# Two factors ahead of their convolution, one projection ahead of a transpose step, and GpSimd held back at a convolution's end

## The chip, the core and the metric

The kernel runs on one core of a Trainium2 chip. The metric is the device time of one execution in microseconds. TensorE (PE in the profile) multiplies, VectorE (DVE) and ScalarE (ACT) work on its results, GpSimd (POOL) prepares weights, and SyncE (SP) issues most transfers. The engines run their own queues in order and meet at semaphores. Work between the matrix products is held in SBUF and in eight PSUM banks.

## The reference

The input is 512 tokens of 1024 features, float32. A first block has two layers: a Mamba-2 mixer with a feed-forward network, and a Conformer convolution module with one. A second block has a feed-forward network, a mixer with two attentions and another feed-forward network. The change concerns the Mamba-2 mixer and the convolution module:

```python
zxbcdt = u @ w_in                                   # z 2048, x 2048, B 4x128, C 4x128, dt 32
xbc = silu(causal_depthwise_conv(xbc, conv_w, conv_b))      # 4 taps
y = ssd_chunked(xs * dt, dt * a, bm, cm)            # 4 chunks of 128 tokens, 4 groups of 8 heads
y = gated_group_rmsnorm(y + xs * d_skip, z, gate_norm)      # rms over each group's 512 features
return y @ w_out
...
h = a * sigmoid(g)                                  # a, g = (u @ w_pw1 + b_pw1) in halves
h = causal_depthwise_conv(h, dw_w, dw_b)            # 31 taps
h = silu(layernorm(h, ln_g, ln_b))
return h @ w_pw2 + b_pw2
```

## The kernel before, in words

**Layout and products.** Features lie on partitions, 128 at a time, the 512 tokens along the row. Each float32 factor is split into a high and a low part, and a product of a 128x128 weight tile with a 128x512 activation is three matmuls: high by high (line 528), low activation by high weight (529), high activation by low weight (530). A projection column from 1024 features is 24 of them (eight tiles). The helper is `linear`.

**Weights.** Eight tiles are a chunk. SyncE loads a chunk into one of two `raw` slots when the chunk two before is split; ScalarE (line 998) or GpSimd (`tensor_copy`, line 2288) rounds the high part into one of four `WH` slots once TensorE has used the chunk four before, and GpSimd subtracts for the low part (line 2290). Which of the two rounds is fixed by `hi_on_act`; GpSimd takes the chunks strictly in order. TensorE's stream of weight tiles is in the order of its program.

**The first mixer.** The string `MAMBA` gives the order of steps, and every engine's program walks it and does its own share of each step. The digits are the group and an index in it.
- `u`, `b`, `c`: a convolved tile (x, B or C; tile 4g+i, 16+g, 20+g). TensorE makes the column, VectorE multiplies it by the norm's factor (`factor`, line 1639), ScalarE makes the first tap (line 1079), VectorE the other three (line 1494 through `STT`), ScalarE the tanh (line 1086) and VectorE the gate (`gates`, line 1494), which lets the bank go. `gates` runs at the next step but for a few kinds of step. For the six tiles in `FIRST` the factor is a step `xu`, `xb` or `xc` of its own, apart from the convolution; for all others it is part of `conv`.
- `z`: a gate column (factor at line 1728, tanh at line 1132, then `gates` again).
- `A`, `B`, `C`, `D`: C times B of a group; transposes of the x tiles (`turned`, line 597), whose token factors VectorE applies (`tokens`, lines 1686 and 1690); states (`states`, line 639); the states' carry over the chunks (lines 1759 and 1762 on VectorE, the first copy at line 1156 on ScalarE) and the first two heads (`head`, PE 632 and 633, ACT 1097 to 1101, DVE 1700 and 1703).
- `E`: two heads' products (lines 699 and 702) and the next two heads. `F`, `H`, `I`: squares of a group; token sums (line 546), root (ACT 1029) and reciprocal (DVE 1783); the spread of the reciprocal over the partitions (`spread`, line 578, bank `qw`), the gain multiplies (line 1494) and the splits for the output product (ACT 1174, DVE 1503).
- `o`: an output column of four tiles, 12 matmuls.

**Banks.** `bank` with `ANY` takes, of the eight, the one whose holder is let go at the earliest step; among equals, the next in turn. The step is that of the program's order, not a time. If the holder has not let go yet, TensorE waits.

**The convolution module's end.** Tiles 3 to 7 have most taps on TensorE (`taps`, line 790). VectorE joins the last tile (`joined`: lines 2006 and 2011, the latter with a tile that ScalarE copied out of PSUM), and `centre` (line 2067) takes the mean of the first four tiles off. Token sums give mean and variance; TensorE spreads them over banks `mw` 1 and `vw` 0. Between these it does `keep_on`: products of the identity with itself that nothing reads (line 554). For each tile follow `less_mean` (line 2106), `scaled` (line 2112), ScalarE's tanh (1336) and linear part (1339), `gated` (line 1494), ScalarE's high part (1344) and VectorE's low part (line 1503). The first tile goes in halves (lines 2124 to 2135). The first four columns of `pw2` go through TensorE together, tile by tile of the input: a slot of 12 matmuls for each, so each slot waits for its tile's low part. The weights for them are chunks 148 to 151, made by GpSimd; 152 and later are rounded by ScalarE behind the last gate.

Of the kernel before, what the change touches and what calls it, by code (L numbers as in the profile page):

```python
# [17 lines left out]
NT = 8  # L18
FF = 22
CT = 8  # L20
NRAW, NSPL = 2, 4
# [74 lines left out]

FIRST = (16, 20, 0, 1, 2, 3)

MAMBA = """
xb0 xc0 b0 xu00 c0 dt0 xu01 u00 z00 A0 xu02 u01 z01 dec0 xu03 u02 z02 u03 B0 z03 b1 C0 c1 D0
u10 E00 u11 E01 u12 E02 u13 E03 F0 A1 b2 H0 B1 I0
C1 z10 z11 D1 z12 z13 E10 o00 c2 E11 o01 u20 E12 o02 u21 E13 o03 F1 u22 A2 H1 o04 o05 u23 B2 b3 I1 o06 o07
z20 C2 z21 D2 z22 z23 E20 o10 c3 E21 o11 u30 E22 o12 u31 E23 o13 F2 u32 A3 H2 o14 o15 u33 B3 I2
C3 z30 z31 D3 o16 z32 E30 z33 E31 o17 o20 E32 o21 o22 E33 F3 o23 H3 o24 o25 I3 o26 o27  # L110
"""


# [119 lines left out]
def build(nc, dram, steps):  # L233
    at, noted = steps.at, steps.noted
    stream = []
    with ExitStack() as ctx:
# [232 lines left out]
        def pe_program(e):  # L469
# [130 lines left out]
            def mamba():  # L600
# [41 lines left out]

                for what, g, i in mamba_order():
                    par = g % 2
                    if what in ("u", "b", "c"):
                        m = conv_tile((what, g, i))
                        if m not in FIRST:
                            linear([("u", m)], [tile(m)], X8, raw_x, ANY)
                    elif what == "z":
                        linear([("z", 4 * g + i)], [column("ssm_w_in", 0, 4 * g + i)], X8, raw_x, ANY)  # L650
                    elif what == "o":
                        linear([("o", g, i)], [[wt("ssm_w_out", 0, 4 * g + j, i) for j in range(4)]],
                               [8 + 4 * par + j for j in range(4)], lambda j: ("x", "g", 4 * g + j), ANY)
                    elif what == "dec":
                        b = bank(("dec", 0), ANY)
                        w.wait_ge(*at("acs"))
                        w.wait_ge(*at("eacs"))
                        for k, src in enumerate((dt_dt, dt_s, acs)):
                            p = e.transpose(b[:, k * P:(k + 1) * P], src, ident)
                        p.then_inc(*did(("sum", "dec", 0)))  # L660
                        b = bank(("dec", 1), ANY)
                        w.wait_ge(*at("dg"))
                        e.matmul(b[:, 0:P], ones, dt_dg, start=True, stop=True).then_inc(*did(("sum", "dec", 1)))
                    elif what == "A":
                        b = bank(("cb", g), ANY)
                        w.wait_ge(*at("uv", 16 + g))
                        w.wait_ge(*at("uv", 20 + g))
                        for c in range(4):
                            cc = slice(c * P, (c + 1) * P)
                            p = e.matmul(b[:, cc], Bf[par][:, cc], Cf[par][:, cc], start=True, stop=True)  # L670
                        p.then_inc(*did(("sum", "cb", g)))
                        turned(("Bt", g), Bf[par], 3, ANY)
                    elif what in "BCD":
                        if what == "C":
                            S = [bank(("S", g, c), ANY) for c in range(3)]
                        if what != "B":
                            for j in ((0, 1) if what == "C" else (2, 3)):
                                states(g, j)
                        if what in "BC":
                            for j in ((0, 1) if what == "B" else (2, 3)):  # L680
                                w.wait_ge(*at("uv", 4 * g + j))
                                turned(("xt", g, j), xs[par][j], 4, ANY)
                        else:
                            head(8 * g)
                            head(8 * g + 1)
                    elif what == "E":
                        n = 8 * g + 2 * i
                        Y = bank(("Y", g, i), ANY)
                        pair = [(slice(64 * k, 64 * k + 64), slice(128 * i + 64 * k, 128 * i + 64 * k + 64), de[2 * k], de[2 * k + 1])
                                for k in range(2)]  # L690
                        w.wait_ge(*at("xdt", g, 3))
                        w.wait_ge(*at("I", g, 2))
                        for k in range(2):
                            w.wait_ge(*at("E", n + k))
                            w.wait_ge(*at("D", n + k))
                        for c in range(4):
                            cc = slice(c * P, (c + 1) * P)
                            for half, col, D, E in pair:
                                p = e.matmul(Y[half, cc], xdt[:, c, col], D[:, cc], start=True, stop=c == 0)  # L699
                            if c:  # L700
                                for half, col, D, E in pair:
                                    p = e.matmul(Y[half, cc], Ist[:, c - 1, col], E[:, cc], start=False, stop=True)
                        p.then_inc(*did(("Y", n), ("Y", n + 1)))
                        if i < 3:
                            head(n + 2)
                            head(n + 3)
                    elif what == "H":
                        b = bank(("gq", g), ANY)
                        w.wait_ge(*at("gacc", g, 3))
                        token_sums(b, acc0, one, True, True).then_inc(*did(("sum", "gq", g)))  # L710
                    elif what == "I":
                        w.wait_ge(*at("grs", g))
                        spread(("qw", g), small("gq", g), ANY)
# [54 lines left out]
            def conformer():  # L768
# [8 lines left out]
                def taps(i, k0, k1):  # L777


                    if k0 == 0:  # L780
                        a = {3: 0, 4: 2, 5: 4, 6: 0, 7: 2}[i]
                        tap_banks[i] = bank(("tap", i, 0), (a,)), bank(("tap", i, 1), (a + 1,))
                    a0 = by_pe.index(i) * W
                    w.wait_ge(*at("xp_lo", i))
                    for k in range(k0, k1, 2):
                        wh, wl, c, ends = weights(("taps", 0, i, k))
                        last = k == TAPS[i] - 2
                        for n, (d, x) in enumerate(((wh, fh), (wh, fl), (wl, fh))):
                            for r, b in zip(halves, tap_banks[i]):
                                p = e.matmul(b, d[r, :], x[r, a0 + k + 1:a0 + k + 1 + T], start=k + n == 0, stop=last and n == 2)  # L790
                        if ends or last:
                            p.then_inc(*did(*([("used", c)] if ends else []), *([("sum", "tap", i)] if last else [])))
# [190 lines left out]
        def act_program(e):  # L983
# [54 lines left out]
            def mamba():  # L1038
# [73 lines left out]
                for steps.now, (what, g, i) in placed(0, mamba_order()):  # L1112
# [7 lines left out]
                        done += 1  # L1120
                    elif what in ("u", "b", "c"):
                        m = conv_tile((what, g, i))
                        if m not in FIRST:
                            round_weights("u", m)
                            conv(m, done)
                            done += 1
# [361 lines left out]
        def dve_program(e):  # L1488
# [81 lines left out]
            def mamba():  # L1570
# [69 lines left out]

                def conv(m, n):
                    x, acc = ps("u", m), tmp[n % 2]
                    if m not in FIRST:
                        factor(m)
                    gates()
                    w.wait_ge(*at("ca", m))
# [320 lines left out]
            def conformer():  # L1967
# [150 lines left out]
                        *did(("cy", i), *((("free", "t", i % 2),) if i >= NT - 2 else ())))  # L2118

                less_mean(0)  # L2120
                w.wait_ge(*at("sum", "vw", 0))
                own()
                for k, c in enumerate(TOKEN_HALVES):
                    TT(cv[0][:, c], cv[0][:, c], ps("vw", 0)[:, c], MUL).then_inc(*did(("cnh", k)))
                for k, c in enumerate(TOKEN_HALVES):
# [2 lines left out]
                for k, c in enumerate(TOKEN_HALVES):  # L2128
                    w.wait_ge(*at("cyth", k))
                    w.wait_ge(*at("zih", k))  # L2130
                    STT(cv[0][:, c], ps("t", k)[:, c], 1.0, tmp[0][:, c], ADD, MUL).then_inc(
                        *did(("cyh", k), *((("cy", 0),) if k else ())))
                for k, c in enumerate(TOKEN_HALVES):
                    w.wait_ge(*at("xhih", k))
                    TT(XL[:, 8, c], cv[0][:, c], XH[:, 8, c].bitcast(F32), SUB).then_inc(*did(*((("x", "cv", 0),) if k else ())))
                less_mean(1)
                scaled(1)
                less_mean(2)
                for i in range(1, NT):
                    if i + 1 < NT:  # L2140
                        scaled(i + 1)
                    gated(i)
                    if i + 2 < NT:
                        less_mean(i + 2)
                    low(8 + i, cv[i], ("cv", i))
                last_sums(11, "s3", 1000, lambda m: ("p2", m), bias=lambda m: V("b_pw2", m))

            def mixer():
# [126 lines left out]
        def pool_program(e):  # L2275
# [3 lines left out]
            for c in range(HEAD, CHUNKS):  # L2279
# [4 lines left out]
                else:  # L2284
                    w.wait_ge(s_raw[r], 16 * (c // NRAW + 1))
                    if c >= NSPL:
                        w.wait_ge(*at("used", c - NSPL))
                    e.tensor_copy(hi, x).then_inc(*did(("hi", c)))  # L2288
                    w.wait_ge(s_pool, did.n)
                e.tensor_tensor(lo, x, hi.bitcast(F32), SUB).then_inc(*did(("split", c)))  # L2290
# [113 lines left out]
```

## Time and profile before

| | us |
|---|---|
| median of three runs | 2471.66 (2470.65 to 2473.01) |
| the profiled execution's own time | 2473.86 |
| its span, first to last instruction | 2472.0 |
| TensorE busy in the span | 2440.2 |
| VectorE busy | 1210.5 |
| ScalarE busy | 864.2 |
| GpSimd busy | 1078.7 |

Times in the text are microseconds from the span's start in the profiled execution, unless they are durations. The first mixer runs to about 440, the convolution module from about 800 to 1010. A wait is the idle time of an engine in front of an instruction, with the instruction that ended it. The granted clock is TensorE's, as a share of full speed.

### The profile page before, as it was taken

The page shows a single profiled execution, that of the slowest core. Times are in us where ns is not written, and L with a number is a line of the kernel's source. Part 1 is how long each engine was busy: PE and PEld are TensorE (multiplying, and loading weights), DVE is VectorE, ACT ScalarE, POOL GpSimd, SP SyncE. Part 2 cuts the span into 40 slices and gives each one's busy share as a digit, 9 for nine tenths or more (in the row PEclk, how much of TensorE's full clock was granted, in tenths as well). Part 3 has the DMA queues.
Part 4 walks back from the last instruction along what each step waited for, and adds up shares of the span by engine and source line. Part 5 has one row for each costly group of instructions (what it writes and reads, how often), then busy time and mean ns, then how long its engine had stood idle before and what let it go on. Part 6 is the DMA issues. An engine that isn't in the chain of part 4 may idle for free.

```text
span 2472.0 us, 31838 instructions
## 1 busy us (share of the span) xinstructions
PE 2440.2 (99%) x13197; PEld 1984.0 (80%) x13197; DVE 1210.5 (49%) x2008; ACT 864.2 (35%) x1357; POOL 1078.7 (44%) x502
## 2 busy tenths in 40 slices
PE   9989989999999999999999999999999999999999
PEld 7778878888888877888888888888766678888887
DVE  7867657654343886554434632215465544322212
ACT  4444444122223415122223232223566742222221
POOL 4434435544444453644444554443322234544443
PEclk9999999999999999999999999999999999999999
DMA  4212213554443221554432233232211122232232
GB/s 161 69 60 74 81 60 111 172 176 163 157 133 99 90 92 54 187 174 159 146 101 94 88 104 101 95 102 77 78 60 52 61 76 95 86 102 94 94 102 85
DMA packets 72287, 257.43 MB, mean 104 GB/s; under 512 B 8144, under 2 KB 8656, under 8 KB 72144
## 3 DMA queue, kind: packets, MB, share of 16 engines
q1 hardware_dynamic: 60768, 216.21, 26.9%
q10 hardware_dynamic: 11376, 39.20, 4.4%
q8 instruction: 104, 1.70, 0.3%
q14 instruction: 39, 0.32, 0.0%
HBM read 253.28 MB, written 2.10 MB: 103 GB/s over the span
## 4 chain that ended last, share of the span: by engine, by line
PE 92%; DVE 6%; ACT 1%; issue 0%; DMA 0%; ACTq 0%; DVEq 0%
PE ps L528 28%; PE ps L530 27%; PE ps L529 27%; PE ps L790 2%; PE ps L597 1%; DVE tmpm L1494 1%; PE ps L578 1%; PE ps L546 1%; PE ps L958 1%; DVE arena L1494 1%; PE ps L891 1%; PE ps L948 1%; PE ps L699 0%; PE ps L554 0%; DVE XL L1503 0%; PE ps L937 0%
## 5 line engine op out<-in xcount | busy, mean ns | idle before, releaser
L2290 POOL TENSOR_TENSOR WL<-raw,WH 128x1024 fp32r<-128x1024 f32 x400 | 972.0, 2432 | 1154.1 <-ACT WH L998 1146.0
L528 PE MATMUL ps<-XH,WH 128*128 128x512 f32 x3144 | 1234.5, 393 | 10.3 <-DVE arena L1494 5.1
L529 PE MATMUL ps<-XL,WH 128*128 128x512 f32 x3144 | 1225.2, 390 | 0.0
L530 PE MATMUL ps<-XH,WL 128*128 128x512 f32 x3144 | 1224.9, 390 | 0.0
L528 PEld LDWEIGHTS ps<-XH,WH 128*128 128x128 f32 x3144 | 591.1, 188 | 143.3 <-issue 7.3
L530 PEld LDWEIGHTS ps<-XH,WL 128*128 128x128 f32 x3144 | 591.2, 188 | 124.0
L529 PEld LDWEIGHTS ps<-XL,WH 128*128 128x128 f32 x3144 | 591.5, 188 | 123.3 <-issue 2.2
L998 ACT ACTIVATE WH<-raw 128x1024 fp32r<-128x1024 f32 x302 | 318.3, 1057 | 720.7 <-PE ps L530 593.0
L1494 DVE SCALAR_TENSOR_TENSOR arena<-arena,ps 128x512 f32<-128x512 f32 x88 | 60.4, 687 | 507.7 <-ACT arena L1207 498.1
L2288 POOL CAST WH<-raw 128x1024 fp32r<-128x1024 f32 x98 | 107.4, 1096 | 217.7 <-PE ps L530 174.9
L1494 DVE SCALAR_TENSOR_TENSOR h<-ps,der,h 128x512 f32<-128x512 f32 (+1 forms) x106 | 77.7, 740 | 176.7 <-PE ps L530 176.7
L1568 DVE TENSOR_TENSOR h<-h,ps 128x512 f32<-128x512 f32 x127 | 84.5, 683 | 105.8 <-PE ps L530 105.8
L1211 ACT ACTIVATE XH<-ps 128x512 fp32r<-128x512 f32 x88 | 52.8, 600 | 178.6 <-DVE ps L1858 92.1
L1820 DVE CUSTOM_DVE_ANT_0 arena<-arena 128x1024 f32<-128x1024 f32 x72 | 96.0, 1371 | 0.0
L1503 DVE TENSOR_TENSOR XL<-ps,XH 128x512 fp32r<-128x512 f32 x92 | 63.6, 692 | 62.5 <-ACT XH L1211 58.6
L1207 ACT ACTIVATE arena<-ps 128x512 f32<-128x512 f32 x88 | 51.6, 586 | 61.7 <-DVE ps L1850 51.6
L1494 DVE SCALAR_TENSOR_TENSOR arena<-ps,vec,arena 128x512 f32<-128x512 f32 (+29 forms) x95 | 64.8, 728 | 0.8
L1494 DVE SCALAR_TENSOR_TENSOR tmpm<-ps,der,tmpm 128x509 f32<-128x509 f32 (+2 forms) x72 | 53.9, 748 | 16.4 <-ACT tmpm L1079 14.7
L1850 DVE TENSOR_TENSOR ps<-ps,rsm 128x512 f32<-128x512 f32 x44 | 30.5, 693 | 37.7 <-PE ps L530 34.0
L1019 ACT ACTIVATE tmpm<-h 128x512 f32<-128x512 f32 x46 | 28.7, 623 | 43.7 <-DVE h L1494 34.8
L1494 DVE SCALAR_TENSOR_TENSOR XL<-h,vec,XH 128x512 fp32r<-128x512 f32 x32 | 40.5, 1265 | 5.0 <-ACT XH L1008 5.0
L1079 ACT ACTIVATE tmpm<-ps,der 128x512 f32<-128x512 f32 x24 | 18.6, 778 | 63.8 <-DVE ps L1639 63.0
(282 smaller groups left out, 1738.9 us busy)
## 6 DMA issues: line engine op xcount, KB each, us to landing
raw<-in_w SPq DMA_DIRECT2D x403, 512.0 KB, 3.4
arena<-in_w_mod ACTq DMA_DIRECT2D x72, 512.0 KB, 4.2
o_out<-h SPq DMA_DIRECT2D x8, 256.0 KB, 2.0
h<-in_x SPq DMA_DIRECT2D x7, 256.0 KB, 6.2
raw<-in_w SPq DMA_DIRECT2D x2, 256.0 KB, 3.9
arena<-in_c ACTq DMA_DIRECT2D x1, 512.0 KB, 4.7
vec<-in_vec SPq DMA_DIRECT2D x1, 295.5 KB, 5.7
h<-in_x ACTq DMA_DIRECT2D x1, 256.0 KB, 3.9
```

The lines of the kernel that those rows point to most:

```text
L528: e.matmul(b, wh, XH[:, x, :], start=i == 0, stop=False)
L529: e.matmul(b, wh, XL[:, x, :], start=False, stop=False)
L530: p = e.matmul(b, wl, XH[:, x, :], start=False, stop=i == len(slots) - 1)
L998: A(WH[:, c % NSPL, :], raw[:, c % NRAW, :], ACT.Copy).then_inc(*did(("hi", c)))
L1207: A(t, ps("gate", n, j), ACT.Tanh, scale=0.5).then_inc(*did(("ft", n, j)))
L1211: A(XH[:, 8 + 4 * (g % 2) + i, :], ps("up", n, j), ACT.Copy).then_inc(*did(("xhi", "a", n, j)))
L1494: return e.scalar_tensor_tensor(out=out, in0=a, scalar=s, in1=b, op0=op0, op1=op1)
L1503: TT(XL[:, slot, :], src, XH[:, slot, :].bitcast(F32), SUB).then_inc(*did(("x", *key), *free))
L1568: TT(h[:, m, :], h[:, m, :], ps(*key), ADD).then_inc(*marks)
L1820: e.tensor_tensor_reduce(out=t, in0=t, in1=crow, scale=1.0, scalar=0.0, op0=MUL, op1=ADD, accum_out=modv[:, i:i + 1]).then_inc(*did(("mod" ...
L2288: e.tensor_copy(hi, x).then_inc(*did(("hi", c)))
L2290: e.tensor_tensor(lo, x, hi.bitcast(F32), SUB).then_inc(*did(("split", c)))
```

## The change

In the first mixer two more tiles, c of group 1 (tile 21) and b of group 2 (tile 18), have their column, factor and ScalarE's first tap at steps of their own, `xc1` and `xb2`, at the places where `c1` and `b2` stood. The other taps, the tanh and the gate are at `c1`, now behind `D0`, and at `b2`, now behind `I0`. In the last row `z30` stands ahead of `C3`. At the convolution module's end VectorE subtracts the mean from the second tile before it scales the first, scales the second tile ahead of the first one's low halves, and in the loop scales a tile behind the low part of the tile two before; a general wait for its own last instruction (`own`) becomes one for the first tile. GpSimd waits, ahead of rounding chunk 151 (the fourth behind that of the last tap), until the last tile is joined.

```diff
+FACTOR_FIRST = FIRST + (18, 21)
 MAMBA = """
-xb0 xc0 b0 xu00 c0 dt0 xu01 u00 z00 A0 xu02 u01 z01 dec0 xu03 u02 z02 u03 B0 z03 b1 C0 c1 D0
-u10 E00 u11 E01 u12 E02 u13 E03 F0 A1 b2 H0 B1 I0
+xb0 xc0 b0 xu00 c0 dt0 xu01 u00 z00 A0 xu02 u01 z01 dec0 xu03 u02 z02 u03 B0 z03 b1 C0 xc1 D0 c1
+u10 E00 u11 E01 u12 E02 u13 E03 F0 A1 xb2 H0 B1 I0 b2
 C1 z10 z11 D1 z12 z13 E10 o00 c2 E11 o01 u20 E12 o02 u21 E13 o03 F1 u22 A2 H1 o04 o05 u23 B2 b3 I1 o06 o07
 z20 C2 z21 D2 z22 z23 E20 o10 c3 E21 o11 u30 E22 o12 u31 E23 o13 F2 u32 A3 H2 o14 o15 u33 B3 I2
-C3 z30 z31 D3 o16 z32 E30 z33 E31 o17 o20 E32 o21 o22 E33 F3 o23 H3 o24 o25 I3 o26 o27
+z30 C3 z31 D3 o16 z32 E30 z33 E31 o17 o20 E32 o21 o22 E33 F3 o23 H3 o24 o25 I3 o26 o27
 """
...
-                    if what in ("u", "b", "c"):
+                    if what in ("xu", "xb", "xc"):
                         m = conv_tile((what, g, i))
                         if m not in FIRST:
+                            linear([("u", m)], [tile(m)], X8, raw_x, ANY)
+                    elif what in ("u", "b", "c"):
+                        m = conv_tile((what, g, i))
+                        if m not in FACTOR_FIRST:
                             linear([("u", m)], [tile(m)], X8, raw_x, ANY)
...
                         last = k == TAPS[i] - 2
+                        if last:
+                            steps.note(("last", "tap", i), c)
...
-                        if m not in FIRST:
+                        if m not in FACTOR_FIRST:
                             round_weights("u", m)
                             conv(m, done)
...
-                    if m not in FIRST:
+                    if m not in FACTOR_FIRST:
                         factor(m)
...
                 less_mean(0)
+                less_mean(1)
                 w.wait_ge(*at("sum", "vw", 0))
-                own()
+                w.wait_ge(*at("cl", 0))
...
+                scaled(1)
                 for k, c in enumerate(TOKEN_HALVES):
                     w.wait_ge(*at("xhih", k))
                     TT(XL[:, 8, c], cv[0][:, c], XH[:, 8, c].bitcast(F32), SUB).then_inc(*did(*((("x", "cv", 0),) if k else ())))
-                less_mean(1)
-                scaled(1)
                 less_mean(2)
+                scaled(2)
                 for i in range(1, NT):
-                    if i + 1 < NT:
-                        scaled(i + 1)
                     gated(i)
                     if i + 2 < NT:
                         less_mean(i + 2)
                     low(8 + i, cv[i], ("cv", i))
+                    if i + 2 < NT:
+                        scaled(i + 2)
...
                     if c >= NSPL:
                         w.wait_ge(*at("used", c - NSPL))
+                    if c == noted("last", "tap", NT - 1) + NSPL:
+
+                        w.wait_ge(*at("cv", NT - 1))
                     e.tensor_copy(hi, x).then_inc(*did(("hi", c)))
```

In the text u10 to u13 are tiles 4 to 7, z4 to z7 the gate columns of the steps z10 to z13, and z12, z13 and z14 those of z30, z31 and z32.

## Rows read from the trace of the kernel before

**Rows 1.** The page, part 1: busy us, share of the span, instructions.

```profile
PE 2440.2 (99%) x13197; PEld 1984.0 (80%) x13197; DVE 1210.5 (49%) x2008; ACT 864.2 (35%) x1357; POOL 1078.7 (44%) x502
```

**Rows 2.** Waits of TensorE: who waited for whom, us in total, times, longest.

```profile
PE ps L528 <- DVE arena L1494: 5.1, 3, 2.9
PE ps L578 <- DVE smallm L1783: 5.0, 1, 5.0
PE ps L639 <- DVE arena L1690: 4.8, 1, 4.8
PE ps L528 <- DVE XL L1503: 2.9, 2, 2.5
...
PE ps L699 <- DVE arena L1703: 1.7, 1, 1.7
PE ps L546 <- DVE arena L2067: 1.6, 1, 1.6
```

**Rows 3.** Windows: length, busy of PE, PEld, DVE, ACT, POOL, granted clock, DMA.

```profile
97.00:131.00 34.00, 34.00 (x267) 27.87 (x265) 30.05 (x46) 21.00 (x49) 12.80 (x8) 1.00 0.19 63
135.00:141.00 6.00, 4.34 (x20) 4.34 (x21) 5.09 (x10) 2.64 (x4) 0.00 (x0) 0.50 0.22 81
326.00:332.00 6.00, 5.87 (x24) 5.61 (x25) 5.87 (x10) 2.86 (x5) 0.00 (x0) 0.50 0.00 0
347.00:350.00 3.00, 0.46 (x3) 0.04 (x1) 3.00 (x6) 2.70 (x6) 0.19 (x1) 1.00 0.00 0
...
947.00:950.00 3.00, 3.00 (x8) 2.32 (x7) 2.79 (x6) 2.35 (x5) 0.00 (x0) 0.50 0.00 0
```

**Rows 4.** VectorE's timeline, groups 0 and 1: start, us, instruction, idle before and releaser.

```profile
91.42 0.69 DVE L1759 TENSOR_TENSOR arena<-arena 128x512 f32<-128x512 f32 x1
...
98.73 2.32 DVE L1494 SCALAR_TENSOR_TENSOR tmpm<-ps,der,tmpm 128x509 f32<-128x509 f32 x3 [0.85 <-ACT tmpm L1079]
...
130.32 0.70 DVE L1639 TENSOR_TENSOR ps<-ps,rsm 128x512 f32<-128x512 f32 x1
...
142.09 0.74 DVE L1494 SCALAR_TENSOR_TENSOR arena<-arena,vec,ps 128x512 f32<-128x512 f32 x1
```

**Rows 5.** Timelines of GpSimd (subtractions) and VectorE (line 1759).

```profile
88.69 2.40 POOL L2290 TENSOR_TENSOR WL<-raw,WH 128x1024 fp32r<-128x1024 f32 x1
...
154.65 2.40 POOL L2290 TENSOR_TENSOR WL<-raw,WH 128x1024 fp32r<-128x1024 f32 x1
...
155.06 2.53 DVE L1759 TENSOR_TENSOR arena<-arena 128x512 f32<-128x512 f32 x1 [0.68 <-ACT arena L1156]
```

**Rows 6.** ScalarE's timeline ahead of the root of group 0.

```profile
134.84 1.28 ACT L1029 ACT_TABLE_LOAD   x1
```

**Rows 7.** TensorE's timeline: first products of z4, z7 and z14.

```profile
141.92 0.48 PE L528 MATMUL ps<-XH,WH 128*128 128x512 f32 x1
...
162.81 0.50 PE L528 MATMUL ps<-XH,WH 128*128 128x512 f32 x1 [2.03 <-DVE arena L1494]
...
350.37 0.50 PE L528 MATMUL ps<-XH,WH 128*128 128x512 f32 x1 [2.91 <-DVE arena L1494]
```

**Rows 8.** VectorE's timeline, group 3: fourth gain multiply, factors of z12 and z13.

```profile
330.26 0.74 DVE L1494 SCALAR_TENSOR_TENSOR arena<-arena,vec,ps 128x512 f32<-128x512 f32 x1
...
337.05 0.69 DVE L1728 TENSOR_TENSOR arena<-ps,rsm 128x512 f32<-128x512 f32 x1 [2.53 <-PE ps L530]
342.49 0.69 DVE L1728 TENSOR_TENSOR arena<-ps,rsm 128x512 f32<-128x512 f32 x1 [4.75 <-PE ps L530]
```

**Rows 9.** Timelines of VectorE and TensorE at the convolution module's end.

```profile
928.52 2.58 DVE L2011 TENSOR_TENSOR arena<-arena 128x511 f32<-128x511 f32 x1
...
931.88 0.43 PE L546 MATMUL ps<-cst,arena 128*32 128x1 f32 x32 [1.64 <-DVE arena L2067]
...
934.78 1.86 PE L578 MATMUL ps<-cst,smallm 128*128 128x128 f32 x8
...
945.13 0.69 DVE L1503 TENSOR_TENSOR XL<-arena,XH 128x512 fp32r<-128x512 f32 x1
```

## The prediction

> **What bounds the kernel now.** I read the page first: TensorE is busy for 2440.2 of 2472.0 us [rows 1], so an edit on another engine counts only where TensorE stands still for it, or runs at half clock afterwards. The waits of TensorE come next [rows 2]. Six rows concern this change: 5.1 us in three waits for a PSUM bank or an output of the first mixer, 5.0 for the reciprocal of line 1783, 4.8 for the states of group 3 (line 639), 2.9 for the low part of a tile (line 1503; its longest, 2.5, is the conformer's), 1.7 for the first head product and 1.6 for the last centred tile. Then the windows [rows 3]. Behind the two long waits the granted clock is 0.50, the lower level of 1.2 GHz: 4.34 us of work at that clock in 135 to 141 and 5.87 us in 326 to 332. Half of such time is lost, so these waits cost about 7.2 and 7.7 us rather than 5.0 and 4.8. The same happens at 947 to 950, behind a wait of 2.5. Idleness alone doesn't settle it: around the wait of 2.9 us at 347 to 350 the clock stayed at 1.00. Last, from 97 to 131 TensorE shows 34.00 us busy of 34 and VectorE 30.05 [rows 3]: both queues are full, VectorE's only pauses are its waits for ScalarE's first tap, and a delay put into its queue reaches TensorE undiminished.
>
> **c1's factor ahead of D0 (xc1 D0 c1).** The projection keeps its place on TensorE. On VectorE the three taps of c1 (2.32 us, ended 91.4) leave the front of D0 and go behind the four head products. Before, the first state multiply (line 1759) started at 91.42 [rows 4], so the taps started at 89.07, as soon as ScalarE's own tap was in. Now the multiply waits only for ScalarE's copy of the states, half a microsecond behind that tap, so about 89.55. But GpSimd runs its subtraction from 88.69 to 91.09 [rows 5]. In group 1 the same line 1759 started at 155.06, 0.41 us into such a subtraction (154.65 to 157.05), and took 2.53 us instead of 0.69, until 0.54 behind GpSimd's end [rows 5]. So the multiply will end at 91.09 + 0.55 = 91.64, against 92.11: D0 gets 0.47 us, not 1.86, and TensorE's wait of 1.7 at the first head product shrinks to 1.2. Behind the heads (96.12) VectorE now does 2.35 us of c1's taps, 0.62 of the next factor, and c1's gate inside the 0.85 it waits for ScalarE anyway. The taps of u10 start at 96.12 + 2.35 + 0.62 + 0.86 = 99.95 instead of 98.73 [rows 4]: **1.2 us later**, and this holds through the four E steps of group 0. Bounds: with no blocking, 0.15 us earlier; with blocking, 1.25 later. I take 1.2, because the row is of the same line.
>
> The Trainium skill (SBUF — State Buffer, Who interferes with whom) has this as a rule: a VectorE instruction with two SBUF inputs and a GpSimd instruction that reads SBUF exclude each other for a whole instruction, and the earlier one wins. The trace agrees (2.53 against 0.69 us), and the rule speaks against this move: by it the chain is 1.2 us later, without it 0.15 earlier. What follows uses the rows alone.
>
> **b2's taps behind I0 (xb2 H0 B1 I0 b2).** The root on ScalarE stood behind the factor (130.32 [rows 4]), one tap of 0.78, VectorE's taps of 2.35, a tanh of 0.6 and a table load of 1.28 at 134.84 [rows 6]. Now the load follows the tap. Counting the 1.2 us: factor 131.55, tap ends 133.07, load 134.4, root and reciprocal 134.85, against 136.6, so 1.75 us sooner. The wait shrinks from 5.0 to about 2.1, and I expect clock 1.00 there. Not all of it arrives. The bank rule hands out the bank that is let go first, by step. u18's bank is now held until C1, so the projection z4, which got the bank of a transpose before, gets that of the spread qw0. That is let go by the fourth gain multiply of I0, which started at 142.09 and ended at 142.83 [rows 4]; 1.72 us sooner is 141.1. TensorE needs some 4.7 us at full clock for the spread, states and transposes behind 134.9, reaches z4 at about 139.6 and starts it at 141.1 instead of 141.92 [rows 7]: **0.8 us gained**. b2's taps, gate and the tokens of C1 end at 148.2, in VectorE's idle time, ahead of D1 (152.0).
>
> **The bank of z7.** z7 waited 2.03 us at 162.81 [rows 7], for z5's gate at the end of D1. By the same rule, with u18 let go later, z7 gets a bank of the states, which VectorE frees inside D1 some 4.5 us earlier, ahead of z6's end. The heads it needs end at 161.3, TensorE reaches E10 at 165.6. **2.0 us gained.** Bounds: 0 if another late bank falls to it, 2.0.
>
> **z30 ahead of C3.** TensorE no longer waits 4.8 us for the tokens, but multiplies z12 (24 products; the next projection took 5.44 us, from one factor's release to the other's [rows 8]) from 321.2 to 326.9 at full clock; its bank is gq2's, long free. The tokens of B3 come at 326.5 to 327.05 as before, C3's states and transposes take until 329.3. z13 gets, as before, qw2's bank, freed by the gain multiply of 330.26 at 331.0 [rows 8]: a new wait of 1.7 us. z13 then ends at 336.65. It ended at 342.45, just before its factor at 342.49 [rows 8], so **5.8 us gained**. VectorE now has z12's factor and gate ahead of the tokens of C3; these end at 336.5, as D3's first states start. That is the tightest place, worth up to 1 us. The wait of 2.9 at z14 [rows 7] stays: its bank is still z13's, let go at the end of D3.
>
> **GpSimd held back at the last taps.** The join of line 2011 has both inputs in SBUF and took 2.58 us from 928.52, where nothing of GpSimd's in the way would make it 0.70 [rows 9]. Now GpSimd's chunk (3.5 us) starts only when it is done: 1.88 us sooner for VectorE. TensorE's fillers end at 930.24, 1.64 ahead of 931.88 [rows 9], and the centred tile is now there at 929.95, so TensorE gains its whole wait. Without that hole I expect the clock to stay up; TensorE's work from 933.3 to 936.6, three fillers and the spread of the mean (1.86 for eight small products [rows 9]), went at half clock; half of it, less what doesn't scale, is another 1.4 us. Together the mean is spread about 3.0 us sooner (933.6 for 936.6). The held chunk is the fourth of pw2, wanted some 20 us later, so its delay of 2.1 us costs nothing; without that cover it would cost 2.1. It now overlaps the small four-column product of the variance, which may wait until 932.8; the variance is then ready at 933.5, as the mean's spread ends, hidden.
>
> **Second tile sooner.** less_mean(1) (0.6) goes into the wait for the variance's spread, and costs the first tile at most 0.1. scaled(1) moves ahead of the first tile's low halves (0.4 later for them, with 1.5 us in hand). The second tile's low part was at 945.13 because less_mean(1), scaled(1), then ScalarE's tanh and linear part, the gate and the high part followed each other only behind the first tile's low halves [rows 9]. By the same durations it is now at 940.9: 3.0 from the mean, 1.2 from the order. TensorE, idle for 2.5 before it, starts the second slot at 941.65 instead of 945.88, and the idle time is 1.2 us. After that VectorE gives a tile every 2.68 us and TensorE takes 12 products, 2.73. If the clock stays at 1.00, the 1.7 us of 947 to 950 [rows 3] come too: **5.9 us gained** (4.2 without). Next in line is the weight chunk that ScalarE rounds behind the gates: it would be split at 961.3, just as TensorE wants it.
>
> **Sum.** 0.8 + 2.0 + 5.8 + 5.9 = 14.5 us. The profiled span 2472.0 becomes 2457.5, its own time 2473.9 (1.9 us around the span) becomes 2459.4. That execution lies 2.2 us above the median 2471.7 of the three runs, so the median becomes 2457.2.
>
> **Rivals.** (1) The clock falls anyway: TensorE works in small bits with 2.1 and 1.5 us of idleness around I0, and with fillers and 1.2 us of idleness in the conformer. For it speaks a wait of only 1.64 that was followed by half clock, against it 2.9 at 347 with none. Price up to 1.4 + 1.7 + 1.7: 2459 to 2462. (2) VectorE's first multiply of D0 slips past GpSimd. Then the E steps are 1.4 us earlier and the median is 2455.8; row 155.06 speaks against it. (3) z30's gain is handed back: C3's tokens, now behind z12's gate, make D3 wait and z13's bank comes late; with both conformer gains at their lower bound that ends in no measurable change, 2467 to 2472. The idle VectorE before 337.05 (2.5 us [rows 8]) speaks against it. (4) Slower: the weights of pw2. GpSimd starts its chunk 2.1 us later and everything behind it in order, while TensorE comes 5.5 us earlier to the chunk that ScalarE and GpSimd prepare after the last gate. Each 1 us that it comes late is 1 us lost; it decides from 14.5 us on, two further chunks of 3.5 us and their loads in series. At 961.3 against 961.4 the first is on time, so I give it little: 2473 to 2478.
>
> **How the numbers follow.** As worked out 0.62, (1) 0.20, (2) 0.09, (3) 0.06, (4) 0.03. The time is that of the first case, 2457.2, whose own range is 2455 to 2459.5. The range of 2453.5 to 2462.5 takes in (1) and (2) with all bounds named, and leaves out (3), (4) and a little of each. A difference under 0.2%, 4.9 us, can't be told from none; faster by more 0.92, within it 0.06, slower 0.02.
>
> **What would show it.** Line 1759 at 89.5 taking about 2.1 us; the wait of line 578 at 2 us and no half clock until 326; no wait at z7; no wait at line 639, but 1.7 at z13 and 2.9 again at z14; line 2011 at 0.70 us; the second slot's wait near 1.2 with clock 1.00. Wrong would make it: half clock at one of the three places, a different bank for z4 or z7, D3 waiting for tokens, or the 961 chunk late.

## The result, and the profile after

The changed kernel takes 2463.19 us (median of 6 runs, 2460.07 to 2464.73), the kernel before 2472.95 (6 runs, 2470.65 to 2473.92): 9.8 us less, a ratio of 0.9959 with a 95% interval of 0.9948 to 0.9971. The forecast was 2457.2, in a range of 2453.5 to 2462.5. So the sign and two thirds of the gain came, and the time lies 0.7 us above the range. The profiled execution took 2464.36 us, its span is 2462.5, against 2472.0: 9.5 us of the forecast 14.5.

The page of the changed kernel, part 1 (answers to [rows 1]), and its waits of TensorE (answers to [rows 2]; from here on lines 528 to 530 are 530 to 532, 578 is 580, 639 is 641, 699 is 705; lines of VectorE and ScalarE are 8 higher, GpSimd's 12):

```profile
PE 2438.8 (99%) x13197; PEld 1981.0 (80%) x13197; DVE 1210.3 (49%) x2008; ACT 863.9 (35%) x1357; POOL 1076.1 (44%) x502
```

```profile
PE ps L530 <- DVE arena L1502: 6.4, 4, 2.9
PE ps L705 <- DVE arena L1711: 2.9, 2, 1.7
PE ps L580 <- DVE smallm L1791: 2.0, 1, 2.0
...
PE ps L530 <- DVE XL L1511: 1.6, 2, 1.2
...
PE ps L530 <- POOL WL L2302: 0.5, 1, 0.5
```

The wait for the reciprocal is 2.0 instead of 5.0, that for the states of group 3 is gone, as is that for the last centred tile, and the second slot waits 1.2 instead of 2.5. New are a second wait for head products, 0.5 us for a weight chunk from GpSimd, and waits for PSUM banks that add up to 6.4 instead of 5.1. TensorE was idle for 8.1 us less (2472.0 less 2440.2, against 2462.5 less 2438.8); of the span's 9.5 the rest is busy time, which the half clock stretches. The windows (length, busy of the five engines, granted clock, DMA), beside [rows 3]:

```profile
136.00:139.40 3.40, 3.40 (x16) 3.40 (x17) 3.33 (x6) 0.51 (x1) 0.20 (x1) 0.50 0.47 154
318.00:324.00 6.00, 6.00 (x34) 5.19 (x33) 4.34 (x8) 2.66 (x3) 0.33 (x1) 1.00 0.29 87
...
330.50:334.00 3.50, 3.50 (x10) 2.71 (x9) 2.83 (x6) 0.78 (x2) 3.25 (x2) 0.51 0.01 5
...
344.20:347.60 3.40, 3.21 (x8) 2.54 (x9) 0.72 (x2) 0.00 (x0) 1.98 (x1) 0.50 0.16 27
...
937.00:950.00 13.00, 12.80 (x56) 10.47 (x57) 11.36 (x20) 9.75 (x16) 0.00 (x0) 1.00 0.00 0
```

In the convolution module the clock is 1.00 throughout. In group 3 the stretch of half clock from 326 to 332 is gone, but two others have come: 3.4 us from 330.6 and 3.4 us from 344.2. Each stands beside a wait for a bank: the first begins 1.5 us after z13's wait has ended, the second 0.2 us before z14's ends, as TensorE's timeline shows (start, us, instruction, idle before and its releaser; answers to [rows 7]):

```profile
142.22 0.50 PE L530 MATMUL ps<-XH,WH 128*128 128x512 f32 x1 [1.23 <-DVE arena L1502]
...
329.12 0.50 PE L530 MATMUL ps<-XH,WH 128*128 128x512 f32 x1 [2.05 <-DVE arena L1502]
...
344.38 0.79 PE L530 MATMUL ps<-XH,WH 128*128 128x512 f32 x1 [2.91 <-DVE arena L1502]
...
957.08 0.47 PE L530 MATMUL ps<-XH,WH 128*128 128x512 f32 x1 [0.45 <-POOL WL L2302]
```

These are z4, z13, z14 and the fifth column of `pw2`. z7 does not wait. Line by line against the span's 14.5 (positions of the same waits in both traces, subtracted):

| stretch | forecast | in the profile |
|---|---|---|
| start to the first heads' wait | 0 | 1.05 later |
| from there to the end of group 2 | 2.8 gained | 3.0 gained |
| group 3, z30 ahead of C3 | 5.8 gained | 2.5 gained |
| convolution module | 5.9 gained | 5.05 gained |
| span | 14.5 | 9.5 |

The first line is not the change's: TensorE's first products, the same in both kernels, ran slowly for longer in this execution. At the same place one product took

```profile
11.62 0.63 PE L531 MATMUL ps<-XL,WH 128*128 128x512 f32 x1
```

here, and 0.39 us before. At its start the kernel before shows products of 0.62 to 0.63 us too, but only from 8.0 to 11.5, where its granted clock is half:

```profile
8.00:11.50 3.50, 3.50 (x10) 2.68 (x10) 3.39 (x6) 3.50 (x6) 0.00 (x0) 0.51 1.03 369
```

In the changed kernel's execution such products run from 7.8 to 13.1, so it is the clock at the start that differed. Over all profiles of this study the first heads' wait begins between 93.5 and 96.2, although none of the edits comes earlier. Of the other lines, the third is the one that failed.

### The profile page after: what moved, and what is told of

The parts are those of the page before. It is cut to its first block, busy times and chain, and to the rows that moved or that the text cites. A ratio compares the mean times of both kernels' runs of the same rounds, so it can differ in the third digit from the quotient of the medians.

```text
span 2462.5 us, 31835 instructions
## 1 busy us (share of the span) xinstructions
PE 2438.8 (99%) x13197; PEld 1981.0 (80%) x13197; DVE 1210.3 (49%) x2008; ACT 863.9 (35%) x1357; POOL 1076.1 (44%) x502
## 4 chain that ended last, share of the span: by engine, by line
PE 92%; DVE 6%; ACT 2%; issue 0%; DMA 0%; POOL 0%; ACTq 0%; DVEq 0%
PE ps L530 28%; PE ps L531 27%; PE ps L532 27%; PE ps L798 2%; PE ps L599 1%; DVE tmpm L1502 1%; PE ps L580 1%; PE ps L548 1%; DVE arena L1502 1%; DVE XL L1511 1%; PE ps L966 1%; PE ps L899 1%; PE ps L956 1%; PE ps L705 0%; PE ps L556 0%; PE ps L945 0%
## 5 line engine op out<-in xcount | busy, mean ns | idle before, releaser
L1105 ACT ACTIVATE arena<-ps,arena 128x128 f32<-128x128 f32 x128 | 36.3, 371 | 11.8 <-PE ps L635 11.8
```

## The experiments

**The change in four parts.** Each kernel is the one before with one part of the change.

```diff
p_c1    ... C0 xc1 D0 c1 | u10 ...                FACTOR_FIRST = FIRST + (21,)
p_b2    ... A1 xb2 H0 B1 I0 b2 | C1 ...           FACTOR_FIRST = FIRST + (18,)
p_z30   z30 C3 z31 D3 ...
p_conf  GpSimd held back, and VectorE's new order in the convolution module
```

p_c1. 

> The kernel before with only c of group 1 taken apart (column, factor and first tap ahead of the states' carry of group 0, the other three taps behind the head products). Forecast's theory: the first state multiply is blocked by GpSimd's subtraction until about 0.55 us behind its end, so it takes about 2.1 us instead of 0.7, TensorE's wait at the first head product shrinks from 1.65 to 1.2, but the taps of u10 start 1.2 us later and a new wait of about 1.7 appears at the second head product; 1.2 us slower in all (2474.2 against 2473.0). Rival, that the multiply slips past GpSimd: 0.15 us sooner, no new wait. The difference is read from the profile, since the times can't resolve 1.2 us.

p_b2. 

> The kernel before with only b of group 2 taken apart (other taps behind the gain multiplies of group 0). The forecast had 2.8 us gained with c1's 1.2 us on the same chain, so by its theory 4.0 us here: wait for the reciprocal 2.0 instead of 5.0, z4 waiting about 1.2 for its bank, no wait at z7 (2469 against 2473). The changed kernel's trace showed half clock behind the wait for the reciprocal, hidden under z4's wait for its bank; by that it stays 4.0. Rival: without c1 in front the half clock is not hidden, or comes later, and takes 1.5 back: 2.5 gained.

p_z30. 

> The kernel before with only z30 put ahead of C3. The forecast: 5.8 us gained, granted clock 1.00 behind the new wait of 1.7 to 2.1 at z13 and behind the wait of 2.9 at z14. Theory after seeing the changed kernel (two stretches at half clock, one behind each of these waits, because they are idle times close together): those stretches come here too, and only 2.5 us are gained (2470.5 against 2473). Rival, that the fall is an accident of that execution or set by the earlier parts of the change: clock 1.00 at both and 5.8 gained (2467).

p_conf. 

> The kernel before with only the convolution module's edits (GpSimd held back, second tile scaled sooner). The forecast: 5.9 us gained (4.2 until the second slot, 1.7 from the clock at 947 to 950). In the changed kernel the wait for the fifth column's weights took 0.6 back. So 5.2 us (2467.8 against 2473). Rival: if the earlier start of this module in the changed kernel made the weights late, the wait of 0.45 is absent and 5.9 are gained; if the clock falls behind the second slot, 3.5.

Measured (10 runs each, 31 of the kernel before, median 2473.25):

| | median us | ratio, 95% interval | gained in the profile, in its stretch | expected |
|---|---|---|---|---|
| p_c1 | 2474.64 | 1.0004 (0.9994 to 1.0013) | -1.3 to the end of group 0 | -1.2 |
| p_b2 | 2470.43 | 0.9987 (0.9978 to 0.9997) | 4.5 to the end of group 2, 3.7 to the end of the mixer | 4.0 |
| p_z30 | 2472.01 | 0.9990 (0.9981 to 0.9999) | 1.5 | 2.5 |
| p_conf | 2468.48 | 0.9980 (0.9971 to 0.9990) | 5.1 | 5.2 |

The four changes added up make 0.9961, the whole change gives 0.9959. No disturbance between the parts shows, though with an interval of 0.001 to either side of each ratio one of a few microseconds could hide. In p_c1 VectorE and GpSimd show the collision as forecast (VectorE, then GpSimd, start, us, instruction):

```profile
88.52 2.09 DVE L1767 TENSOR_TENSOR arena<-arena 128x512 f32<-128x512 f32 x1 [1.33 <-ACT arena L1164]
```

```profile
87.66 2.40 POOL L2298 TENSOR_TENSOR WL<-raw,WH 128x1024 fp32r<-128x1024 f32 x1
```

The multiply, 0.69 us elsewhere, ends at 90.61, 0.55 behind GpSimd's 90.06, and TensorE waits 1.18 and then 1.68 at the two head products; so this part costs 1.3 us and brings nothing. p_z30 decides on the failed step. Its windows:

```profile
331.20:334.60 3.40, 3.40 (x10) 2.65 (x9) 2.73 (x5) 1.46 (x2) 2.47 (x2) 0.51 0.02 5
334.60:344.80 10.20, 8.26 (x42) 6.65 (x41) 6.84 (x12) 6.10 (x15) 3.28 (x2) 1.00 0.29 103
344.90:351.70 6.80, 5.92 (x14) 4.67 (x15) 1.41 (x3) 0.24 (x1) 2.67 (x2) 0.50 0.23 77
```

With nothing else of the change in, half clock follows both waits again, here even for 6.8 us behind z14's. So the other parts of the change don't bring it. It is not certain in every execution either: nine of the ten took 2469.97 to 2472.83 us at a mean granted clock of 0.995 or 0.996, one took 2467.51 at 0.999, which is the time that the rival expected. p_b2's profile has two stretches too, 6.8 us at 319 (TensorE waits through 2.6 of them) and 3.4 at 346, where the kernel before had one: that is the 0.8 us between its two numbers.

**The idle times of group 3, filled.** The same work is done several times over in TensorE's idle time; nothing that is waited for changes.

```diff
+    turned(("xt", g, j), xs[par][j], 4, ANY, 5 if (g, j) == (3, 3) else 1)   # both: repeats of a transpose
...
+                if keys[0] == ("o", 1, 6):                                  # f_both only
+                    keep_on(bs[0], 24)
```

f_both. 

> The changed kernel with both idle times of TensorE in group 3 filled: the transposes of the last x tile are made five times over instead of once (2.1 us more, in the wait of 2.05 for z13's bank), and 24 small products of the identity stand ahead of the output column before z14 (2.9 us, in the wait for z14's bank). What is waited for is untouched, so by itself this gains nothing. Theory, that these two idle times bring the two stretches at half clock behind them: granted clock 1.00 from 318 to 360, about 3.3 us gained over the changed kernel's profile (1.75 at z13, 1.5 at z14; checkpoint at the last wait of the mixer 434.4 instead of 437.7). Rival, that the clock falls there for another reason: the stretches stay, nothing gained, or up to 0.3 lost.

f_first. 

> The changed kernel with only the first of the two idle times filled (transposes of the last x tile five times over). If each stretch at half clock belongs to the idle time just ahead of it: the one at z13 is gone (1.75 gained), the one at z14 stays. If it is the two idle times together that count (the kernel before kept clock 1.00 behind the same wait of 2.9, alone at 347): both are gone and 3.3 are gained. If idleness isn't the cause: nothing.

Windows of f_both, then of f_first:

```profile
318.00:330.00 12.00, 11.70 (x70) 10.13 (x69) 10.67 (x17) 5.49 (x8) 0.68 (x1) 1.00 0.13 43
330.00:342.00 12.00, 12.00 (x85) 11.06 (x84) 9.26 (x15) 6.69 (x16) 6.32 (x4) 1.00 0.28 88
342.00:354.00 12.00, 12.00 (x74) 9.75 (x74) 3.41 (x5) 2.94 (x8) 4.60 (x3) 1.00 0.28 89
```

```profile
318.00:330.00 12.00, 11.70 (x71) 10.14 (x70) 10.81 (x17) 5.48 (x8) 0.54 (x1) 1.00 0.15 46
...
341.50:345.00 3.50, 3.49 (x8) 2.78 (x9) 0.55 (x1) 0.00 (x0) 1.82 (x1) 0.52 0.18 47
```

With both filled, the clock is 1.00 from 318 to 354; the mean granted clock of the five executions is 0.998 to 1.000, that of the changed kernel's six 0.996 to 0.999. The 24 products before z14 took 5.5 us and not 2.9 (the profile shows 48 instructions for them, two for each), 2.6 too many; in spite of them the mixer is 1.1 us shorter than in the changed kernel, so 3.7 without the excess, against 3.3 expected. That execution is the fastest of its five; in the medians f_both is 8.7 us below its partner and the changed kernel 9.8, so the times don't show the gain. With only the first filled, the stretch at z13 is gone (1.7 gained) and the one at z14 stays: each goes with the idle time just ahead of it. Medians: f_both 2463.68 (5 runs, ratio to the kernel before 0.9968, 0.9953 to 0.9982), f_first 2461.66 (4 runs, 0.9952, 0.9937 to 0.9967), the kernel before beside them 2472.34.

The Trainium skill describes this (TensorE: Matmul & The Clock Gate, HAM oscillation — how this bites in real kernels): waits between groups of products let the clock fall back to half, again and again. The traces agree in the direction. In them, the same wait is followed by half clock in some executions and not in others, and of waits of like length some are never followed by it. All profiles of the study, by wait (every wait for another engine of 0.9 us or more, behind the first 10 us):

| wait of TensorE | us | half clock behind it |
|---|---|---|
| first or second head products | 1.6 to 1.7 | 0 of 14 |
| reciprocal of group 0 | 5.0 | 6 of 6, 6.8 us |
| | 2.0 | 4 of 8, 3.4 us |
| bank of z4 | 2.15 | 0 of 4 |
| | 0.9 to 1.2 | 0 of 4 |
| bank of z7 | 2.03 | 0 of 6 |
| states of group 3 | 4.8 | 6 of 6, 3.4 or 6.8 us |
| bank of z13 | 2.05 | 4 of 5, 3.4 us |
| bank of z14 | 2.9 | 8 of 11, 3.4 or 6.8 us |
| last centred tile | 1.64 | 5 of 5, 3.4 us |
| second slot | 2.5 | 5 of 5, 3.4 us |
| | 1.2 | 0 of 9 |

So the length of a wait does not decide alone: 2.05 us at z13 was followed in 4 of 5, 2.03 at z7 in none of 6; 1.64 at the last centred tile in 5 of 5, 1.6 to 1.7 at the head products in none of 14. What sets them apart stays open. Ahead of z7's wait and the head products' TensorE had made a whole column, 24 products of 128x512, ahead of z13's and the centred tile's small products; but small ones stand ahead of z4's too, and large ones ahead of the second slot's.

**z13's gate ahead of the carry, and c1 put back.**

```diff
                     elif what == "D":
+                        if g == 3:
+                            gates()                       # w_gate
                         for c in (1, 2):
...
-... C0 xc1 D0 c1
+... C0 c1 D0                                             # w_noc1
```

w_gate. 

> The changed kernel with z13's gate ahead of the states' carry of D3 on VectorE, which lets z14's bank go about 4.5 us sooner. The multiply of the carry starts 0.6 us later. Expected: z14's wait of 2.91 gone and with it the stretch at half clock behind it: 2.9 + 1.5 = 4.4 gained in the profile; the stretch at z13 stays. Rival, that z14 then waits for something else that comes at the same time, or that the first head products of group 3 now wait for the carry: 0 to 1 gained.

w_noc1. 

> The changed kernel with c of group 1 whole again at its old place. Forecast's theory of 1.2 us lost on VectorE's chain: the wait at the second head product (1.67) is gone, that at the first is 1.65 again, and everything from there is 1.2 to 1.3 us sooner, to the end of the mixer. Rival: z4's bank and the waits behind it take it back, 0.

w_gate: 2458.38 (4 runs, ratio 0.9939, 0.9924 to 0.9954). Its waits for a bank add up to 4.5 us instead of 6.4:

```profile
PE ps L530 <- DVE arena L1502: 4.5, 4, 2.2
```

z14's wait is gone (of these 4.5 us z4's wait is 2.15 and z13's 2.04), the clock is 1.00 from 331 to 356, and the mixer is 4.9 us shorter, for 4.4 expected. The gate itself, in the changed kernel and then in w_gate, stands behind the eight operations of D3 on VectorE and ahead of them:

```profile
343.64 0.68 DVE L1502 SCALAR_TENSOR_TENSOR arena<-ps,arena 128x512 f32<-128x512 f32 x1
```

```profile
336.42 0.69 DVE L1502 SCALAR_TENSOR_TENSOR arena<-ps,arena 128x512 f32<-128x512 f32 x1 [0.67 <-ACT ps L1140]
```

The times agree: w_gate is 14.0 us below its partner, the changed kernel 9.8. w_noc1: 2462.12 (4 runs, 0.9955, 0.9940 to 0.9970), not to be told from the changed kernel by its time. In the profile one wait at line 705 is left, and 1.3 us are back at the reciprocal:

```profile
PE ps L705 <- DVE arena L1711: 1.7, 1, 1.7
```

**The convolution module's two halves, and the late chunk.**

```diff
p_pool   only:  +  if c == noted("last", "tap", NT - 1) + NSPL: w.wait_ge(*at("cv", NT - 1))
p_order  only:  the order of less_mean, scaled and low on VectorE
w_152, on the changed kernel:
+                round_weights("p2", 4, ahead=0)
                 sqrt_table()
```

p_pool. 

> The kernel before with only GpSimd's chunk held back until the last tile is joined. Forecast's terms: line that joins the last tile at 0.70 us instead of 2.58, TensorE's wait of 1.64 for the last centred tile gone, no half clock at 933, so the mean is spread 3.0 us sooner and the second slot starts 3.0 us sooner; its wait of 2.5 stays, and with it, by the idleness theory, the stretch at half clock behind it. 3.0 gained (checkpoint at the last wait of the module 1008.0 instead of 1011.0). Rival, that the held chunk or the later blocked product of the variance takes it back: 1 or less gained.

p_order. 

> The kernel before with only the order of VectorE at the convolution module's end changed. Forecast's term: second slot 1.2 us sooner, its wait 1.3 instead of 2.5; if a wait of that size keeps clock 1.00, as in the changed kernel, another 1.7, less up to 0.6 if the fifth column's weights come late: 2.3 to 2.9 gained. Rival, that the clock falls behind the wait of 1.64 at the last centred tile and stays low: 1.2 gained.

w_152. 

> The changed kernel with ScalarE rounding the fifth column's weights ahead of its load of the square root's table instead of behind it, 1.5 us sooner. The wait of 0.45 us for those weights is gone, and 0.6 gained to the last wait of the module. Rival, that the weights were late through their load or GpSimd's subtraction: no change. The times can't resolve it, the profile does.

p_pool took 2470.52 (10 runs, 2468.81 to 2474.05; ratio 0.9987, 0.9978 to 0.9996), 3.3 us less than the 2473.79 beside it, for 3.0 expected. Its profile, however, shows the slowest of the ten, 2474.05, and no gain. VectorE's join takes 0.69 us and TensorE doesn't wait for the centred tile, yet the clock falls:

```profile
930.00:936.70 6.70, 6.70 (x90) 6.22 (x89) 1.47 (x5) 2.41 (x4) 2.95 (x2) 0.50 0.22 79
```

TensorE has no idle time there, but only small products: token sums of 32 by 1, spreads and fillers of the identity. Half of 6.7 us is what the edit had saved in waiting and at the stretch of 3.4 us [rows 9]. p_order: 2471.71 (10 runs, 0.9993, 0.9984 to 1.0002), in the profile 2.1 us gained, the sum of 1.2 for the order, 1.5 for the clock (1.00 behind the wait of 1.2) and 0.6 lost to the chunk; by its times alone it can't be told from the kernel before. w_152: 2461.02 (4 runs, 0.9951, 0.9938 to 0.9965). ScalarE rounds at 950.77, ahead of the table:

```profile
950.77 1.04 ACT L1006 ACTIVATE WH<-raw 128x1024 fp32r<-128x1024 f32 x1
951.83 1.28 ACT L1044 ACT_TABLE_LOAD   x1
```

and TensorE's wait for the chunk is gone: it was the order on ScalarE, not the load or GpSimd. In this one profile a stretch of half clock at 922.2, again among the small products, hid the 0.6 us: the module is 0.7 us longer in it than in the changed kernel.

**All of it together.** w_noc1, w_gate, f_first's repeats and w_152 in one kernel.

best. 

> The changed kernel with c of group 1 whole at its old place (1.2 to 1.3 us, as measured), z13's gate ahead of the carry of D3 (4.4 to 5.0, as measured), the transposes of the last x tile five times over in the wait for z13's bank (1.7, as measured) and the fifth column's weights rounded sooner (0.6). If they add up, 8 to 8.6 us under the changed kernel: 2454.5 to 2455.5 against 2463.2, and no stretch at half clock from 320 to 1000. Rival: the parts share one saving, the first head product of group 3 waits for the carry once z14 comes sooner: 2457 to 2459.

It takes 2454.95 us (5 runs, 2453.21 to 2455.99), the kernel before beside it 2473.79: a ratio of 0.9925 (0.9913 to 0.9938), 18.8 us less, where the changed kernel's 2463.19 is 9.8 less than its own partner. In the profile the mixer is 7.7 us shorter than in the changed kernel (1.3 + 4.9 + 1.7 = 7.9 by the parts) and the module 0.8. Its windows in group 3:

```profile
318.00:330.00 12.00, 11.71 (x71) 10.15 (x70) 10.94 (x19) 4.24 (x7) 3.27 (x2) 1.00 0.01 3
330.00:342.00 12.00, 12.00 (x70) 10.02 (x70) 8.26 (x14) 6.45 (x15) 6.21 (x5) 1.00 0.29 92
```

One stretch of half clock is left between the start and the end, at 132, behind the reciprocal.

## Why the prediction was right in direction and too high in size

**c1: right, and a cost.** Forecast: line 1759 starting at about 89.55, blocked, ending at 91.64; in the trace (1.05 us later throughout) it starts at 90.60, takes 2.08 and ends at 92.68. The taps of u10 come 1.3 us later for 1.2, in p_c1 alone as in the changed kernel. The row of group 1 [rows 5] held. So did the rule of the Trainium skill (SBUF — State Buffer, Who interferes with whom) that spoke against this move, that the two engines exclude each other for a whole instruction: 2.08 us here, 2.09 in p_c1. The move brings nothing that pays for it, as w_noc1 shows.

**b2: right, the clock wrong, at no price.** The reciprocal's wait is 2.01, and z4 starts where forecast, since VectorE's gain multiply sets it. The work up to z4 was taken too long: 4.7 us at full clock in the forecast, 3.9 in f_both. "I expect clock 1.00 there" failed in the profile of the changed kernel (136.0 to 139.4) and in three others, and held in four. Where it fell, z4 waits 0.9 to 1.2 for its bank, where it held, 2.15: the slow clock was hidden behind the wait for that multiply. **z7's bank**: right, no wait. Together 3.0 for 2.8.

**z30: the step that failed.** The forecast read: "TensorE no longer waits 4.8 us for the tokens ... z13 then ends at 336.65 ... so 5.8 us gained". The waits came as forecast: none at the states, 2.05 for 1.7 at z13 (TensorE got there 0.3 sooner), 2.91 at z14. In idle time that is 4.78 less 2.05, or 2.7 us gained. The other 3.1 us of the term were the half clock of 326 to 332 [rows 3], and they rested on TensorE keeping full clock behind the new wait and behind the old one at z14. Neither held: half clock behind z13 cost 1.75 and behind z14 1.5. The forecast took the one row in which a wait of 2.9 left the clock alone [rows 3] as evidence; it is one of three in eleven, so that row was luck. The rival "the clock falls anyway" had 0.20 and was priced at I0 and in the convolution module, not at these two places. f_both supports the cause: with the idle times filled, the clock stayed. Since the same wait sometimes leaves it alone, one profile would not show it; three with z13's wait filled (f_both, f_first, the last kernel) have no stretch there, against four of five without. At z14 three with the wait filled or gone (f_both, w_gate, the last kernel) have none, against eight of eleven with it. By the profiles as a whole the order before loses about as much to the clock as the new one: added up over group 3, half clock lasts 6.8 us in five of the six profiles that have the wait of 4.8 and 10.2 in the sixth; in the four with z30 moved and neither wait filled or removed it lasts 3.4, 6.8, 6.8 and 10.2. What moving z30 gained is idle time; the clock came only where the new waits were filled or removed.

**The convolution module: right, less 0.6.** Line 2011 takes 0.69 us (forecast 0.70), the second slot waits 1.18 (1.2), the clock behind it is 1.00, and the second slot comes 4.2 us sooner (4.2), the third 5.8. VectorE's small product of the variance, forecast to wait for GpSimd's held chunk, took 1.99 us and was hidden:

```profile
924.08 0.69 DVE L2019 TENSOR_TENSOR arena<-arena 128x511 f32<-128x511 f32 x1
...
926.42 1.99 DVE L1502 SCALAR_TENSOR_TENSOR smallm<-smallm 128x4 f32<-128x4 f32 x1
```

Then the fifth column's chunk was 0.45 us late, with the restart 0.6; another 0.2 against the forecast is spread over the slots and stays unexplained. The forecast had the mechanism as the rival that ends slower, and had set the chunk at 961.3 against a demand at 961.4, with 0.1 us to spare. p_conf shows the same 0.47 us alone.

**The range.** The start of the profiled execution cost 1.05 us that no part of the change decides. The forecast also counted from a median of 2471.7, and the kernel before took 2472.95 beside the result, 1.3 us more; 2471.7 less the measured 9.8 would be 2461.9. So the 0.7 us above the range owes something to that, while the missing third of the gain does not. The range reached 5.3 us above the forecast, for the clock at three places; with the clock at z13 and z14 (3.3) and the chunk (0.6) in it, the forecast would have been 2461.1, and the range would have held the time.

## What to carry to other kernels

An idle time of TensorE can have two prices: its length, and half clock behind it, 1.5 to 1.7 us for each stretch of 3.4. The second came behind some waits and never behind others of the same length, so read it from several profiles of the wait in question, not from one. A move that turns one wait of 4.8 into another of 2.1 gained the difference in length here, but not the clock; count that only when the wait is gone or filled. Before moving work that covers a wait, look at who holds the bank that is waited for: one gate of 0.7 us, put ahead of eight operations instead of behind them, was worth 4.9 us here, as much as the largest part of the change.

## What the runs showed of the hardware that was not expected

- The same instructions with the same waits get half clock in one execution and not in the next: behind the wait of 2.0 at the reciprocal in 4 of 8, behind the 2.9 at z14 in 8 of 11. At 1.5 to 1.7 us for each stretch, this may be a good part of the spread of the times (2469.3 to 2475.6 for the kernel before, in 31 runs, the fastest at a mean clock of 0.997, the others at 0.995 or 0.996); only one of these executions was traced.
- Half clock also came without idle time, among small products: 6.8 us from 929.9 in p_pool and 3.4 us from 922.2 in w_152. The fillers of the identity don't prevent it there. In group 3 no half clock came where repeated transposes filled z13's wait (one profile each of f_both, f_first and the last kernel) or fillers z14's (one of f_both).
- The first products run at half clock for a time that differs between executions of the same code, which moves everything behind them by up to 2.7 us (the first heads' wait begins at 93.5 to 96.2).
